# Half-width units and a spread gather in the experts, and normalisers of the delta net moved into the last projection

**Trace summary.** How to read it: one execution, slowest core, us unless ns; L and a number is a source line. 1 busy time by engine, 2 the same in 40 slices (tenths; PEclk the granted TensorE clock), 3 DMA queues, 4 the chain that set the end, 5 groups by cost and what they waited for, 6 DMA issues and landing times.

```text
span 2176.5 us, 57529 instructions
## 1 busy us (share of the span) xinstructions
PE 2061.2 (95%) x26586; PEld 1466.3 (67%) x26586; DVE 454.4 (21%) x1055; ACT 401.4 (18%) x914; POOL 159.5 (7%) x234
## 2 busy tenths in 40 slices
PE   6999889899999999999988898999999999999997
PEld 2565459744444444444755787899987989999896
DVE  1155436511000000001544354200000000001010
ACT  3014433312000000002144232540000100000000
POOL 0002036110000000000011440000000000000000
PEclk8999889989999999999988899899999999999999
DMA  9221440062222222222342502599999999999995
GB/s 350 78 69 58 155 156 4 23 173 70 77 75 73 76 76 77 77 77 58 97 144 97 130 4 79 208 348 368 355 364 338 372 347 346 374 353 365 336 371 208
DMA packets 216213, 402.98 MB, mean 185 GB/s; under 512 B 12192, under 2 KB 82848, under 8 KB 215840
## 3 DMA queue, kind: packets, MB, share of 16 engines
q1 hardware_dynamic: 215968, 399.23, 53.3%
HBM read 398.13 MB, written 1.05 MB: 183 GB/s over the span
## 4 chain that ended last, share of the span: by engine, by line
PE 90%; DMA 3%; ACT 2%; DVE 2%; issue 2%; POOL 0%; SPq 0%; DVEq 0%; POOLq 0%; ACTq 0%
PE ps L1184 20%; PE ps L1046 14%; PE ps L1241 11%; PE ps L624 7%; PE ps L1065 7%; PE ps L620 4%; PE ps L1005 4%; PE ps L559 2%; DMA ring<-in_w_mod 2%; PE ps L819 2%; PE ps L1190 2%; PE ps L837 2%; PE ps L830 1%; PE ps L1212 1%; PE ps L575 1%
## 5 line engine op out<-in xcount | busy, mean ns | idle before, releaser
L1184 PE MATMUL ps<-ring,arena 128*32 128x256 f32 x7936 | 445.4, 379 | 0.1
L1184 PEld LDWEIGHTS ps<-ring,arena 128*32 128x32 f32 x7936 | 379.7, 110 | 46.2 <-issue 3.7
L1046 PE MATMUL ps<-aT,ring 128*128 128x512 f32 x704 | 305.1, 596 | 3.4 <-ACT aT L1352 3.4
L1046 PEld LDWEIGHTS ps<-aT,ring 128*128 128x128 f32 x704 | 134.8, 192 | 173.7 <-issue 173.2
L1241 PE MATMUL ps<-ring,arena 128*32 128x256 f32 x4224 | 232.5, 379 | 0.0
L1241 PEld LDWEIGHTS ps<-ring,arena 128*32 128x32 f32 x4224 | 207.5, 110 | 18.8
L624 PE MATMUL ps<-aT,ring 128*128 128x512 f32 (+1 forms) x448 | 172.6, 545 | 5.6 <-ACT aT L1352 5.6
L1065 PE MATMUL ps<-arena,ring 128*128 128x512 f32 x352 | 151.3, 592 | 1.6 <-DVE arena L2087 1.6
L2068 DVE SCALAR_TENSOR_TENSOR hT<-ps,mcol,hT 128x256 f32<-128x256 f32 x104 | 43.6, 478 | 515.8 <-PE ps L1155 314.5
L624 PEld LDWEIGHTS ps<-aT,ring 128*128 128x128 f32 x448 | 86.4, 195 | 89.1 <-issue 81.4
L1065 PEld LDWEIGHTS ps<-arena,ring 128*128 128x128 f32 x352 | 66.8, 190 | 86.1 <-issue 83.7
(11 more groups left out here) (248 smaller groups left out, 2016.7 us busy)
## 6 DMA issues: line engine op xcount, KB each, us to landing
ring<-in_moe_gu SPq DMA_DIRECT2D x352, 512.0 KB, 6.4
ring<-in_moe_down SPq DMA_DIRECT2D x176, 512.0 KB, 6.1
ring<-in_w_mod SPq DMA_DIRECT2D x96, 512.0 KB, 7.1
ring<-in_w_in SPq DMA_DIRECT2D x44, 512.0 KB, 3.7
ring<-in_ffn_gu SPq DMA_DIRECT2D x44, 512.0 KB, 3.5
ring<-in_ffn_down SPq DMA_DIRECT2D x22, 512.0 KB, 3.5
ring<-in_w_out SPq DMA_DIRECT2D x8, 512.0 KB, 12.3
ring<-in_w_out SPq DMA_DIRECT2D x16, 256.0 KB, 11.2
```

Of the source, the lines that this page charges most:

```text
L1046: mm = pe.matmul(ps[banks[2 * u + x]][:, :], w[:, k4, P * x:P * x + P], aT[:, k, :], start=(k == 0), stop=(k == KD - 1))
L1184: mm = pe.matmul(out, x, ring[:, s[0]:s[0] + 2, c0:c0 + P], start=first, stop=(k == KD - 1), skip_group_check=True)
```

**Timings so far.**

| what | value |
|---|---|
| median time | 2171.98 us |
| the profiled execution's own time | 2178.24 us |
| span of its profile | 2176.5 us |
| PE busy | 2061.2 us, 95% |
| PE weight loads busy | 1466.3 us, 67% |
| VectorE (DVE) busy | 454.4 us, 21% |
| ScalarE (ACT) busy | 401.4 us, 18% |
| GpSimd (POOL) busy | 159.5 us, 7% |
| DMA, mean over the span | 185 GB/s |
| L1184 gate and up products, busy | 445.4 us |
| L1241 down products, busy | 232.5 us |
| PE waits of L559 for the ring (w_mod) | 30.0 us in 11 waits, longest 10.1 |
| one expert, from the first gate and up product to the next expert's (1575.07 to 1673.22 us) | 98.15 us |

**Task.**

```python
# GDN
qkv = jax.nn.silu(centred_dwconv(jnp.concatenate([q, k, v], axis=-1), conv_w))
q = l2norm(to_heads(q, GDN_HEADS)) * GDN_DK ** -0.5      # x * rsqrt(sum(x*x) + EPS)
k = l2norm(to_heads(k, GDN_HEADS))

# experts, D_FF = 2816 = 22 * 128, moe_gate_up 8 x 1024 x 5632, moe_down 8 x 2816 x 1024
def swiglu(h, w_gu, w_down):
    g, u = jnp.split(h @ w_gu, 2, axis=-1)
    return (jax.nn.silu(g) * u) @ w_down
for e in range(N_EXPERTS):
    y = y + combine[..., e:e + 1] * swiglu(h, w_gu[e], w_down[e])
```

**Modification.** The sixth super-block of an expert becomes one full round and one round of four half units (block 21 in two halves of 64 columns, for groups 1 and 2), so that nothing is computed twice. The activations are turned by whole transposes, two super-blocks at a time, the last two at the fifth down block. The gather of the next expert's tokens is cut into eight parts, one before each of the down blocks 8 to 15. In the layers, ScalarE computes the reciprocal norms of q and k after the block before the last of the projection, with the table loads that this needs; VectorE's `gdn_keys` moves to the end of the projection, and PE's and ScalarE's to the start of attention. Attention's transposes use banks 6 and 7 in place of 2 and 3. The modulation inside attention goes from four column blocks to two (one before `gdn_keys`, one before the third tile), and the one inside GDN from four to six.

```diff
--- before.py
+++ after.py
@@ -200,10 +200,16 @@
 
 def moe_rounds(sb):
 
-    units = [(4 * sb + u // SG, u % SG) for u in range(12 if sb < SUPERS - 1 else 6)]
-    while len(units) % 4:
-        units.append(units[len(units) - 6])
-    return [units[i:i + 4] for i in range(0, len(units), 4)]
+    units = [(4 * sb + u // SG, u % SG, 0) for u in range(12 if sb < SUPERS - 1 else 4)]
+    rounds = [units[i:i + 4] for i in range(0, len(units), 4)]
+    if sb == SUPERS - 1:
+        rounds.append([(FC - 1, g, part) for g in (1, 2) for part in range(2)])
+    return rounds
+
+
+def moe_width(sb, r):
+
+    return P // 2 if sb == SUPERS - 1 and r == 1 else P
 
 
 def moe_banks(sb):
@@ -214,7 +220,7 @@
 SCATTER_BANK = (2, 3, 4, 5)
 
 
-MOD_PLACES = {"attention": (0, 4, 8, 6, 5), "gdn": (0, 8, 12, 0, 2), "gla": (1, 0, 4, 0, 2)}
+MOD_PLACES = {"attention": (0, 4, 6, 0, 5), "gdn": (0, 6, 12, 0, 2), "gla": (1, 0, 4, 0, 2)}
 TILE_ORDER = [[0, 1, 2, 3], [1, 0, 3, 2]]
 CHUNK_ORDER = [[0, 1, 2, 3, 4, 5, 6, 7], [3, 2, 1, 0, 7, 6, 5, 4]]
...
@@ -580,7 +586,7 @@
                 turn_row(last - 1, bank).then_inc(S["modT_psum"], 1)
                 G.filled(bank, "mod")
 
-            def early_modulation(layer, place, part=slice(0, 4)):
+            def early_modulation(layer, place, part=slice(0, 6)):
                 ahead, first, last, pair, bank = MOD_PLACES[place]
                 if layer + ahead < LAYERS:
...
@@ -695,26 +701,27 @@
                     G.filled(2 + tile % 2, "kvtok")
 
             def attention(layer):
+                early_modulation(layer, "attention", slice(0, 1))
+                gdn_keys(layer)
                 for i in range(TILES):
                     if i == 2:
-                        early_modulation(layer, "attention")
+                        early_modulation(layer, "attention", slice(1, 2))
                     if i < TILES - 1:
                         pe.wait_ge(S["qk"], G.next("qk"))
                     else:
                         pe.wait_ge(S["qk_last"], G.next("qk_last"))
                     if layer == 0 or i >= 2:
-                        pe.wait_ge(*G.emptied(2 + i % 2))
+                        pe.wait_ge(*G.emptied(6 + i % 2))
                         for hh in range(4):
                             q = att[:, i, 2 * hh:2 * hh + 2, :]
-                            mm = pe.transpose(ps[2 + i % 2][:, P * hh:P * hh + P], q, ident)
+                            mm = pe.transpose(ps[6 + i % 2][:, P * hh:P * hh + P], q, ident)
                         mm.then_inc(S["qT_psum"], 1)
-                        G.filled(2 + i % 2, "qT")
+                        G.filled(6 + i % 2, "qT")
                     pe.wait_ge(*G.emptied(4))
                     mm = pe.transpose(ps[4][:, 0:P], att[:, i, 8:10, :], ident)
                     mm.then_inc(S["kT_psum"], 1)
                     G.filled(4, "kT")
                 early_end(layer, "attention")
-                gdn_keys(layer)
                 pe.wait_ge(S["qT"], G.now("qT"))
                 pe.wait_ge(S["kT"], G.now("kT"))
...
                     mm.then_inc(S["gT_psum"], 1)
-                    G.filled(bank, "xe")
+            def gather(places, first=0, last=KD):
+
+                for k in range(first, last):
+                    bank, q = 5 - k // 4, k % 4
+                    if q == 0:
+                        pe.wait_ge(*G.emptied(bank))
+                    for tile in range(2):
+                        for j in range(4):
+                            o = P * k + 32 * j
+                            mm = pe.matmul(ps[bank][32 * j:32 * j + 32, SLOTS * q:SLOTS * q + SLOTS],
+                                           btok[:, tile, o:o + 32], places[:, tile, :],
+                                           start=(tile == 0), stop=(tile == 1), skip_group_check=True)
+                            if q == 0 and tile == 0 and j == 0:
+                                pay_all(mm)
+                    if q == 3:
+                        mm.then_inc(S["xe_psum"], 1)
+                        G.filled(bank, "xe")
 
             def scatter(places, e=None):
...
@@ -1175,20 +1182,21 @@
                         k = per * kp + kk
                         for r, units in enumerate(rounds):
                             o = 256 * (r % 2)
-                            for j, (f, g) in enumerate(units):
-                                out = ps[banks[r // 2]][32 * j:32 * j + 32, o:o + 256]
+                            w = moe_width(sb, r)
+                            for j, (f, g, part) in enumerate(units):
+                                out = ps[banks[r // 2]][32 * j:32 * j + 32, o:o + 2 * w]
                                 x = xe[:, k, 32 * g:32 * g + 32]
-                                c0 = (WIDE if not last else 256) * kk + P * (f - 4 * sb)
+                                c0 = (WIDE if not last else 256) * kk + P * (f - 4 * sb) + w * part
                                 first = k == 0 and r % 2 == 0
                                 if s[1] == s[0] + 1:
-                                    mm = pe.matmul(out, x, ring[:, s[0]:s[0] + 2, c0:c0 + P], start=first,
+                                    mm = pe.matmul(out, x, ring[:, s[0]:s[0] + 2, c0:c0 + w], start=first,
                                                    stop=(k == KD - 1), skip_group_check=True)
                                     if r == 0 and j == 0 and kk == 0:
                                         pay_all(mm)
...
@@ -1203,16 +1211,19 @@
 
             def transposed(sb):
 
-                rounds = moe_rounds(sb)
                 pe.wait_ge(S["mgu_act"], G.at("mgu_act", acts[sb]))
                 bank = 4 + sb % 2
                 pe.wait_ge(*G.emptied(bank))
-                for r in range(len(rounds)):
+                for r in range(len(moe_rounds(sb))):
+                    if moe_width(sb, r) == P:
+                        mm = pe.transpose(ps[bank][:, P * r:P * r + P], mact[:, 3 * sb + r, :], ident)
+                        if r == 0:
+                            pay_all(mm)
+                        continue
                     for j in range(4):
-                        mm = pe.matmul(ps[bank][32 * j:32 * j + 32, P * r:P * r + P],
-                                       mact[:, 3 * sb + r, 32 * j:32 * j + 32], ident, start=True, stop=True)
-                        if r == 0 and j == 0:
-                            pay_all(mm)
+                        part = ident.rearrange("p (g h c) -> p g h c", g=2, h=2)[:, :, j // 2, :]
+                        mm = pe.matmul(ps[bank][32 * j:32 * j + 32, P * r:P * r + 64],
+                                       mact[:, 3 * sb + r, 32 * (j % 2):32 * (j % 2) + 32], part, start=True, stop=True)
                 mm.then_inc(S["aT_psum"], 1)
                 turned[sb] = G.filled(bank, "aT_sb")
...
@@ -1223,16 +1234,19 @@
                 for sb in range(SUPERS):
                     gate_up(sb, before_it if sb == 0 else None)
                     acts[sb] = G.seen("mgu_act")
-                    if sb >= 1:
+                    if sb in (2, 4):
+                        transposed(sb - 2)
                         transposed(sb - 1)
+                for bank in (6, 7):
+                    pe.wait_ge(*G.emptied(bank))
                 if after is not None:
                     pe.wait_ge(S["gm"], G.now("gm"))
-                    gather(after)
-                for bank in (6, 7):
-                    pe.wait_ge(*G.emptied(bank))
                 for f in range(FC):
                     s = block_in()
-                    if f == 10:
+                    if after is not None and 8 <= f < 8 + KD:
+                        gather(after, f - 8, f - 7)
+                    if f == 4:
+                        transposed(SUPERS - 2)
                         transposed(SUPERS - 1)
                     if f % 4 == 0:
...
@@ -1410,6 +1424,16 @@
                         exponentials(3)
                     if n == CONVD_AFTER:
                         convolved(layer)
+                    if n == SUMS_AFTER:
+                        qk_norms(layer)
+                        silus()
+                logs()
+                sc.wait_ge(S["gate_f"], G.next("gate_f"))
+                sc.wait_ge(S["gscan_psum"], G.next("gscan_psum"))
+                act_(eg[:, :, :, :].rearrange("p a b c -> p (a b c)"), ps[1][:, 0:64], ACT.Exp).then_inc(
+                    S["eg"], G.up("eg"))
+
+            def qk_norms(layer):
                 logs()
                 for c, bank in zip(QK_ORDER, QK_BANKS):
...
                     act_(crn[:, c, t0:], crn[:, c, t0:], ACT.Exp, scale=-0.5).then_inc(S["qk_rn"], G.up("qk_rn"))
-                sc.wait_ge(S["gate_f"], G.next("gate_f"))
-                sc.wait_ge(S["gscan_psum"], G.next("gscan_psum"))
-                act_(eg[:, :, :, :].rearrange("p a b c -> p (a b c)"), ps[1][:, 0:64], ACT.Exp).then_inc(
-                    S["eg"], G.up("eg"))
 
             def log_part(n):
...
@@ -1467,14 +1487,14 @@
```

(41 more changed lines are left out.)

**Effect.** The kernel now needs 2.6% less time.

The changed kernel took 2114.99 us (median of four runs, 2111.8 to 2117.72) beside 2171.61 us before (four runs, 2169.15 to 2181.84): a ratio of 0.9737, 95% interval 0.9715 to 0.9760. That is 57 us less, where 33 were forecast. The profiled execution took 2117.72 us, its span is 2115.9 us. The profile of the kernel before is of an execution of 2178.24 us, 6.6 us above its median, so the two spans differ by 60.6 us and not by 57.

What follows compares the result with a forecast made beforehand. The prediction took PE as the bound among the experts, busy 99.77 of 100 us. It took 15 us off for the experts and 18 for the layers: 2172 - 15 - 18 = 2139 us, range 2126 to 2156.

Steps and rivals of the forecast that it cites:

- the sum for the stretch ahead of the scores: Layers, projection's end to attention's scores: 39.3 us becomes about 20, 19 less, as waits, norms, scaling and two column blocks go.
- the term for whole transposes: Experts, turning of activations: whole transposes take PE about as long as the four narrow products they replace, so nothing.
- ScalarE's norms and VectorE's scaling go from the path: Layers, ahead of attention's scores: norms and key scaling move behind the last projection block, part of the 19 us less.
- GDN gets two column blocks back and takes 9 us more: Layers, GDN: 13 ring blocks missing instead of 5; 8 more are 11.6 us, partly hidden by PE's work: 9 us more.
- Half units save 1.73 us per expert: Experts, sixth super-block: half units halve the second of two equal 3.46 us rounds, 13.8 us for eight experts.
- Spreading the gather saves its idle time, 0.5 us per expert: Experts, gather: spreading removes most of its idle time, up to 1.32 us; counted as 0.5 per expert, 4 in all.
- 3 us of the experts' savings are lost to the ring: Experts: demand of 367 GB/s, under the 387 seen but over the mean, may lose some savings, leaving 15 us.
- The way to the other side: Experts held by DMA turn PE's savings into ring waits; GDN's longer stall at low clock eats attention's gain: about 2174 us.

**Why the prediction was wrong.**

The direction was right, but the predicted 2139 us lay 24 us above the measured 2115 and the range ended at 2126. The main cause of the measured outcome lies in two separate places. In the two layers PE no longer stands waiting between the projection and attention's scores, and so does its work there at the full clock: these stretches went from 39.3 to 11.9 us and from 38.6 to 12.2, of which the delta net (GDN), which got two column blocks of the modulation more, takes back 21.9. In the experts PE is the bound and has less to do: 25.9 us less, where 15 were forecast. The layers' part alone saves 29 us and the experts' part alone 28 (2147.95 and 2148.7 us beside 2176.82), and together they save 57 (2114.99 beside 2171.61). The step that failed is the sum for the stretch ahead of the scores, which has no term for the work that stays there getting faster; a second is the term for whole transposes, put at nothing. Point by point:

- **Scores of attention start about 20 us after the projection, 19 less.** Wrong in size: in layer 0 it takes 11.9 us, 27.4 less, and in layer 1 12.2, 26.4 less. This is the term that failed most, as it counts in both layers. The wait for w_mod, the norms, the scaling and two column blocks were rightly taken off, but what stays was left at the length that it had in the kernel before, and a good part of that was at the half clock. The granted clock in this stretch was 0.62 before and 1.00 after. The 27.4 us divide as follows. PE's idle time fell from 11.5 to 0.6 us, 10.9 less. The two column blocks that moved away are about 3.0 us each at the full clock (1.99 us of products, 0.98 of turning), 6.0 together. With them the changed kernel's 11.3 us of busy time would be 17.3; the kernel before took 27.8 for the same work, and the 10.5 us between are the clock's. This division is worked out and was not measured apart. The head of the kernel before varies too: with the same code it took 34.7 us at a clock of 0.75 in layer 0 of the run that had only the experts' part of the change. The Trainium skill, page "TensorE: Matmul & The Clock Gate", section "HAM oscillation — how this bites in real kernels", describes waits for DMA that drop the clock, so that the work behind each wait starts slow. The trace agrees: with granted clocks of 1.00 and 0.67 over the two stretches, eight records of one product took 1.00 us in the changed kernel's head and 1.94 behind the wait for w_mod in GDN.
- **ScalarE's norms and VectorE's scaling go from the path.** Right, and worth more than their length. With the norms alone put back behind the projection the kernel took 2133.68 us beside 2171.64, by the ratios to the kernel before 17 us more than as changed. Its stretches from the projection to the scores were 7.1 and 7.4 us longer, although ScalarE's eight passes take 5.0 us in layer 0: behind the wait the clock was low (0.82 and 0.74 over the two stretches, 1.00 with the norms early), and the 16 transposes of the keys went from 2.2 to 3.76 us in layer 0.
- **GDN gets two column blocks back and takes 9 us more.** Nearly right: 11.1 and 10.8 us. The ring's missing blocks are 13 in place of 5, the waits for them in layer 0 went from 8.7 to 11.4 us, at a mean clock of 0.67 over the stretch (0.65 before). With the modulation split four and four as before, and the rest changed, the three stretches from the projection through GDN's modulation took 94.9 us against 92.9 in layer 0 and 80.5 against 77.1 in layer 1: the split as such is worth about 5 of the 32 us that the layers gained net. Taken alone from the changed kernel, the norms' place is worth about 15 (the 7.1 and 7.4 above). The rest, some 12 us, belongs to the keys' new place, the other banks, the column block ahead of the keys, or to these together; no run tells them apart.
- **Half units save 1.73 us per expert.** Nearly right: the sixth super-block of an expert's gate and up products went from 6.91 to 5.34 us, 1.57 less.
- **Whole transposes save nothing.** Wrong: 1.28 us per expert, by the chain 3.74 us before (five times 0.66 and 0.44) and 2.46 after (twice 0.81, 0.59 and 0.25). With the narrow products put back alone the kernel took 2128.63 us beside 2176.82, by the ratios about 10 us more than as changed. A whole float32 tile takes 0.135 us in a pair of turned super-blocks, four narrow products take 0.22. The prediction names no row for its term. The whole transposes ahead of the scores in the kernel before stood at some 0.21 to 0.26 us each, and these too ran at the low clock: whoever prices by them, as if at the full clock, gets nothing for the change. The Trainium skill, page "TensorEngine Tiling (Array Packing)", section "Restrictions", lists the float32 transpose mode among the things that column tiling turns off. That fits these numbers, 32-column products slower than the whole tile, but no run here tells the effect of the mode from that of the number of instructions.
- **Spreading the gather saves its idle time, 0.5 us per expert.** Right in kind, too small in size: the idle time in six gathers was 5.4 us before and 0.4 after, 0.8 each. With the gather in one piece again the kernel took 2125.47 us beside 2171.64, some 10 us more than as changed by the ratios, with intervals that overlap, and 7.0 us over seven experts by the trace, 5.6 of them idle time of PE.
- **3 us of the experts' savings are lost to the ring.** Not borne out as a wait: the ring moved 369 GB/s over five experts at a share of 1.01 (356 GB/s and 0.98 over six before), PE was busy 472.27 of 472.70 us, and it waited for no block. A DMA share near 1 did not mean that DMA was the bound. Yet the savings above (half units, transposes, the gather's idle time and its 0.2 us less of products) add up to about 26 us over seven experts, and the trace has 21.9, from 677.6 to 655.7; other runs with the same experts' code have 652.6 to 658.1. Some 1 to 7 us do not arrive: an expert went from 96.8 us to 93.7 in the mean, 3.1 less where 2.2 were forecast. They stand in the chain as products that took slightly longer, and what lengthens them stays open.
- **The way to the other side,** PE's savings in the experts turning into waits for the ring and a longer stall in GDN eating attention's gain, did not come about; its second half is real but smaller than the gain, 21.9 us against the 53.8 that the stretches ahead of the scores gained.

**What to carry to other kernels.**

Before the durations of a stretch are used to price what stays in it, look at the granted clock there: behind waits the same products took up to twice as long here (1.94 us against 1.00), and a change that closes the waits is paid a second time by the clock. A wait can be worth more than its length where dense work follows it. Whether the stream of weights or PE is the bound is read from who waits for whom and not from a DMA share of 0.99.

**What the runs showed of the hardware that was not expected.**

- A full 128 x 128 float32 transpose costs 0.135 us of PE at the full clock, less than four 32-column products side by side that do the same (0.22 us).
- DMA's busy share reached 1.01 over 473 us at 369 GB/s, and a stretch of 6 us within it had 406 GB/s at 1.02: from a share of 0.97 to 0.99 (352 to 359 GB/s) the rate could still rise by several per cent.
- The gather, 128 records of small products in one piece, had idle time of up to 2.0 us in it, behind its 96th to 110th record in the kernel before, and of 0.9 to 1.6 us behind 89 to 117 records or a few dozen products after it when it stood among the down products in one piece. Cut into pieces of 16 at the same place, with other products between them, it kept one hole of 0.4 us in all. The cause is open.
